# A first expert pass with two experts of two tiles, and a new order of passes, in a two-layer mixture-of-experts kernel

**Profiler page.** One profiled execution on the slowest core, in us unless ns is written; L12 is line 12 of the kernel. 1 busy time (PEld: TensorE's weight loads), 2 busy tenths in 40 slices (PEclk: granted clock), 3 DMA queues, 4 the chain that ended last, 5 costly groups with the idle time before them and its releaser, 6 DMA issues. The chain is left out here.

```text
span 1375.6 us, 20330 instructions
## 1 busy us (share of the span) xinstructions
PE 1305.0 (95%) x8226; PEld 693.7 (50%) x8226; DVE 629.7 (46%) x1294; ACT 335.7 (24%) x574; POOL 198.4 (14%) x328
## 2 busy tenths in 40 slices
PE   6999999999999995698999999999999999999997
PEld 3555536865456331233374446888874643433332
DVE  7739645446556331121567994232643532111006
ACT  5422342434012110010346552110001111111113
POOL 4100000001000110010320307904400001010000
PEclk9999999999999998899999999999999999999999
DMA  9811110155647999999932111132036488999994
GB/s 373 358 62 62 62 61 20 46 214 216 237 176 281 360 424 425 424 422 425 376 135 101 71 61 61 62 122 77 8 136 285 153 317 342 421 392 420 391 418 194
DMA packets 43247, 316.06 MB, mean 230 GB/s; under 512 B 7166, under 2 KB 7174, under 8 KB 24208
## 3 DMA queue, kind: packets, MB, share of 16 engines
q1 hardware_dynamic: 35112, 296.34, 54.2%
q0 software_dynamic: 7584, 17.33, 3.3%
q10 hardware_dynamic: 456, 1.08, 0.2%
HBM read 302.11 MB, written 22.56 MB: 236 GB/s over the span
## 5 line engine op out<-in xcount | busy, mean ns | idle before, releaser
L2235 PE MATMUL m_ps<-store,par 128*32 128x512 f32 (+2 forms) x896 | 148.6, 594 | 0.0
L2235 PE MATMUL mix_ps<-store,par 128*32 128x512 f32 (+2 forms) x688 | 119.4, 611 | 24.7 <-DMA store<-in_gu 14.5
L1135 PE MATMUL mix_ps<-y_t,store 128*128 128x512 f32 x320 | 142.7, 599 | 0.0
L2904 PE MATMUL mix_ps<-y_t,store 128*128 128x512 f32 (+1 forms) x384 | 139.2, 521 | 1.4 <-ACT y_t L3038 1.4
L2904 PEld LDWEIGHTS mix_ps<-y_t,store 128*128 128x128 f32 x384 | 72.8, 190 | 66.0 <-issue 62.8
L1135 PEld LDWEIGHTS mix_ps<-y_t,store 128*128 128x128 f32 x320 | 59.2, 190 | 71.6 <-issue 70.7
L2129 POOL DMA_INDIRECT y_t<-x_rows,m_token x25 | 25.5, 1019 | 458.4 <-DVE m_token L2115 201.8
L2377 DVE TENSOR_TENSOR m2r_a<-m2r_a,m_ps 128x256 f32<-128x256 f32 x22 | 9.3, 421 | 171.0 <-ACT m2r_a L2298 171.0
L2235 PEld LDWEIGHTS m_ps<-store,par 128*32 128x32 f32 (+2 forms) x896 | 46.0, 119 | 81.2 <-issue 81.2
L2235 PEld LDWEIGHTS mix_ps<-store,par 128*32 128x32 f32 (+2 forms) x688 | 36.4, 121 | 90.7 <-issue 90.7
L2257 PE MATMUL m_ps<-store,m2r_a 128*32 128x512 f32 (+2 forms) x448 | 76.3, 595 | 0.6 <-ACT m2r_a L2302 0.6
(11 more groups left out here) (807 smaller groups left out, 2142.4 us busy)
## 6 DMA issues: line engine op xcount, KB each, us to landing
store<-in_gu SPq DMA_DIRECT2D x52, 2048.0 KB, 15.4
store<-in_dn SPq DMA_DIRECT2D x52, 1024.0 KB, 15.4
store<-in_w_in SPq DMA_DIRECT2D x14, 2048.0 KB, 11.0
store<-in_w_ada SPq DMA_DIRECT2D x12, 2048.0 KB, 9.1
mods<-in_gu SPq DMA_DIRECT2D x8, 2048.0 KB
store<-in_w_out SPq DMA_DIRECT2D x4, 2048.0 KB, 8.1
mods<-in_dn SPq DMA_DIRECT2D x8, 1024.0 KB
store<-y_rows SPq DMA_DIRECT2D x8, 1024.0 KB, 9.9
```

Of the source, the lines that this page charges most:

```text
L1135: last = pe.matmul(ps[:, bank_of(n), :], w[:, k, j * P:(j + 1) * P], m.a_t[:, k, :], start=(k == 0), stop=(k == KD - 1))
L2235: last = pe.matmul(ps[who, 2 + j % 2, :], xt[:, k, who], w[:, k, :], start=(k == 0), stop=(k == KD - 1))
L2904: last = pe.matmul(pz[:, n % 4, cols], w[:, k, j * P:(j + 1) * P], m.a_t[:, k, cols], start=(k == 0), stop=(k == KD - 1))
```

**Starting point.**

| what | value |
|---|---|
| median of three runs | 1373.76 us |
| the profiled execution: own time, span | 1377.37 us, 1375.6 us |
| TensorE busy | 1305.0 us (95%) |
| VectorE, ScalarE, GpSimd busy | 629.7, 335.7, 198.4 us |
| mean granted TensorE clock | 0.986 |
| HBM traffic over the span | 236 GB/s |

**Computes.**

```python
def hier_moe(h, w_router_grp, w_router_exp, w_gate, w_up, w_down):
    ...
    grp_idx = jnp.argmax(grp_logits, axis=-1)
    ...
    sel_logits = jnp.einsum('tg,tge->te', grp_onehot, exp_logits)
    top_val, top_idx = lax.top_k(sel_logits, TOP_K_IN_GROUP)
    w_k = jax.nn.softmax(top_val, axis=-1) * p_grp[:, None]
    expert_id = grp_idx[:, None] * EXPERTS_PER_GROUP + top_idx
    combine = ...                       # weight of each token for each expert, zero for the others
    def expert_step(acc, ws):
        wg, wu, wd, gate_col = ws       # 1024x256, 1024x256, 256x1024
        y = (jax.nn.silu(hf @ wg) * (hf @ wu)) @ wd
        return acc + gate_col[:, None] * y, None
```

**Patch.** The first pass now holds two experts of two tiles each (4 and 3) in place of expert 4 with four tiles, and `runs1` is laid out anew, still with 64 tiles. `of_first` is built for each of the two experts in its own columns. The down part of the sixth unit is loaded once the rows are normalised and the ranking is out, ahead of the wait for the first pass's rows; its up part stays behind that wait. Loads of the sixth unit and of those that take places freed by the first pass stay in pieces of 1,024 columns.

```diff
-    e0 = c.units[0][0]
-    assert c.base[e0] == 0 and c.cap[e0] == P
-    nth, of_first = sb("nth", [P, NT]), ...
+    first = list(dict.fromkeys(who for who, _ in c.units[0:NU] if c.base[who] < P))
+    assert sum(c.cap[e] for e in first) == P
+    nth, of_first = sb("nth", [P, len(first), NT]), ...
...
-            pe.wait_ge(first_hot, t + 1)
+            pe.wait_ge(first_hot, len(first) * (t + 1))
...
-            st.link(dve.tensor_copy(nth[:, t0:t1], pr[:, t0:t1, e0]))
+            for i, e in enumerate(first):
+                st.link(ts(nth[:, i, t0:t1], pr[:, t0:t1, e], float(c.base[e]), None, ALU.add))
             for t in range(t0, t1):
-                ts(of_first[:, t, :], c.row_of[:], nth[:, t:t + 1], both[:, t, e0:e0 + 1], ALU.is_equal, ALU.mult).then_inc(first_hot, 1)
+                for i, e in enumerate(first):
+                    s = slice(c.base[e], c.base[e] + c.cap[e])
+                    ts(of_first[:, t, s], c.row_of[:, s], nth[:, i, t:t + 1], both[:, t, e:e + 1], ALU.is_equal, ALU.mult).then_inc(first_hot, 1)
...
+        n = NU - 1
+        if c.units[n][0] >= c.F:
+            sp.wait_ge(x.order_r, 1)
+        job = job_of(n)
+        sp.wait_ge(x.a_ready, 2 * NT)
+        if c.gate is not None:
+            sp.wait_ge(x.kept, 1)
+        load_down(sp, m, c, n, job)
+        for t in range(NT):
+            sp.wait_ge(x.rows_in[t], 16)
         sp.wait_ge(x.tr, 1)
-        if c.units[NU - 1][0] >= c.F:
-            sp.wait_ge(x.order_r, 1)
-        for n in range(NU - 1, NU):
-            load_up(sp, m, c, n, job_of(n))
-            load_down(sp, m, c, n, job_of(n))
+        load_up(sp, m, c, n, job)
...
-        runs1 = [(4, 4), (3, 3), (r(15), 1), (2, 3), (r(16), 1), (1, 3), (r(17), 1), (0, 3), (r(18), 1), (r(19), 1), (r(3), 3)]
-        runs1 += [(r(9), 2), (r(10), 2), (r(20), 1), (r(21), 1), (r(22), 1), (r(23), 1), (r(24), 1), (r(2), 3), (r(11), 2), (r(12), 2)]
-        runs1 += [(r(7), 2), (r(0), 4), (r(8), 2), (r(5), 2), (r(6), 2), (r(25), 1), (r(4), 3), (r(13), 2), (r(14), 2)]
-        runs1 += [(r(26), 1), (r(1), 3)]
+        runs1 = [(4, 2), (3, 2), (2, 3), (r(16), 1), (1, 3), (r(17), 1), (0, 3), (r(18), 1), (r(21), 1), (r(22), 1), (r(23), 1), (r(24), 1)]
+        runs1 += [(r(9), 2), (r(10), 2), (r(11), 2), (r(12), 2), (r(7), 2), (r(0), 4), (r(8), 2), (r(13), 2), (r(14), 2), (r(2), 4)]
+        runs1 += [(r(19), 1), (r(20), 1), (r(15), 2), (r(5), 2), (r(1), 4), (r(6), 2), (r(26), 1), (r(4), 3), (r(25), 1), (r(3), 3)]
```

More of the change, by code:

```diff
@@ L1681, in mix_and_route @@
     first_hot, half = sem("fhot"), sem("half")
+    x.kept = kept
     a_done, chosen, own_t = x.exps, x.chosen, sem("ownt")
@@ L1708, in mix_and_route @@
     dest = sb("dest", [P, 1, NS])
-    e0 = c.units[0][0]
-    assert c.base[e0] == 0 and c.cap[e0] == P
-    nth, of_first = sb("nth", [P, NT]), m.t_row[:].rearrange("p (t n) -> p t n", t=NT)
+    first = list(dict.fromkeys(who for who, _ in c.units[0:NU] if c.base[who] < P))
+    assert sum(c.cap[e] for e in first) == P
+    nth, of_first = sb("nth", [P, len(first), NT]), m.t_row[:].rearrange("p (t n) -> p t n", t=NT)
     x.hs, x.h, x.ht = a[1][:, 256:512], a[1][:, 512:768], a[1][:, 768:1024].rearrange("p (k n) -> p k n", k=2)
-    x.rows_buf, x.h_buf = a[0], a[1]
+    x.rows_buf, x.h_buf, x.a_ready, x.rows_in = a[0], a[1], a_ready, rows_in
     key, pick, hit = sb("key", [NE, NE]), sb("pick", [NE, NE]), sb("hit", [NE, NE])
@@ L1754, in sync @@
                 sp.dma_start(c.x_rows[t * P:(t + 1) * P, :], a[t]).then_inc(rows_in[t], 16)
-        for t in range(NT):
-            sp.wait_ge(rows_in[t], 16)
     def gpsimd(pool):
@@ L1938, in scalar @@
         act.wait_ge(rank, NT)
-        act.wait_ge(first_hot, NT)
+        act.wait_ge(first_hot, len(first) * NT)
         act.activation(rk[:], pr, ACT.Copy).then_inc(rk_r, 1)
```

**Predicted.** The prediction took the first block's experts to be bound by the loads of their weights. From 1373.76 us it took 4.6 us for the filled DMA gap and added 0.4 us for VectorE: 1369.6 us, range 1365.5 to 1374.8.

**Outcome.** The edit hardly moved the run time (-0.16%).

The changed kernel takes 1371.50 us, the median of 20 runs (1369.77 to 1377.22), against 1373.86 us before (20 runs): ratio 0.9984, 95% interval 0.9978 to 0.9990. That is 0.16% or 2.4 us less by the medians, with an interval of 1.4 to 3.0 us: faster, by about half of what was forecast. The ratios further down leave out three executions of the experiments that ran far slower than the others of their kernel (1788, 3458 and 4739 us).

What follows compares the result with a forecast made beforehand.

Steps and rivals of the forecast that it cites:

- the loads bound the stretch: First block's experts: from 510 to 530 us DMA is full at 421 GB/s while TensorE works 7.57 of 20 us.
- DMA idle time at its start: Ahead of the load-bound stretch, each microsecond of idle DMA engines, once filled, should come off the end.
- the stretch ends about one pass after the last load: About 26 units of 3 MB must come after the first pass; experts' work ends about one pass after the last.
- The gap of 1.92 MB: Between 448 and 460 us, DMA left 1.92 MB unmoved against 421 GB/s; 3 MB queued at about 441 us saves 4.6 us.
- The early down part: Sixth place's down load starts only about 5 us sooner; what it vacates falls idle before 441 us; benefit nothing.
- the new order only moves waits: Last two passes call for as many new units as in the old order, so TensorE's earlier waits only move.
- VectorE's extra work: Ahead of the first pass, two half blocks and a second column of places instead of one: 0.4 us later.
- The way to slower: Expert 3 or 4 exceeds 64 tokens, so an extra tile runs behind the passes: about 1387 us in all.
- The likeliest case: Whole kernel faster by over 0.2%, given chance 0.62.
- the case that was given 0.21: Whole kernel's time within 0.2% of the time before, given chance 0.21.

**Why the prediction was half right.**

The main cause of the measured gain is the second unit that is queued when the first pass ends. The first pass frees two places instead of one, the DMA engines no longer fall idle between the end of the first pass and that of the second, and the fifteenth pass, one of the last that wait for weights, comes 3.4 to 4.5 us sooner after the first gather (196.0 and 195.0 us in two profiles of the changed kernel, 199.5 us before). VectorE takes about 1.1 us of it back, since it builds two half blocks for each token tile ahead of the first pass. With one block of 128 columns again (and the second expert's rows of the first pass left out) the first gather came 1.14 us sooner and the kernel took 0.9978 times the time of the kernel before; with the second unit held back besides until the second pass's up products are done, 1.0009 times (1.0000 to 1.0019), and the way to the fifteenth pass was again 199.5 us. So the queued second unit is worth 0.31% or 4.3 us, uncertain by some 2 us by the two intervals. The changed kernel beside the latter took 0.9987 times.

Point by point:

- That the loads bound the stretch, and that DMA idle time at its start is what can be won, was right. That the stretch ends about one pass after the last load was near: the last wait for weights is the fifteenth or the sixteenth pass's, and from the end of the sixteenth's it takes 15.6 us to the end of the passes, in which TensorE waits 1.2 us for VectorE. The gain carries through, as these waits move with the loads.
- The gap of 1.92 MB, forecast at 4.6 us, was filled: its four stretches moved 408 to 442 GB/s. It brought 4.3 us by the runs, within whose uncertainty the forecast lies. Single profiles scatter around it: to the fifteenth pass it takes 199.5 to 200.1 us where one unit follows the first pass and 193.6 to 196.0 us where two do. In the first profile 0.47 MB less than before was moved in the 8 us from 440 to 448 us (330 and 348 GB/s against 397 and 392), but this was no loss: the early down part had been moved ahead of it, and with that part put back the way took 195.1 us, as in the changed kernel.
- The early down part, forecast at nothing, brings nothing: with it put back the ratio was 0.9985 against 0.9984.
- That the new order only moves waits held nearly for this order, but not for the reason given, two new units in each of the last two passes. An order near the old one that also has two in each cost 10 us more: its eleventh pass needs 62 of 78 MB and holds up the work behind it on TensorE for 7.7 us. In this change the fifteenth pass stands behind 69 MB, as before. With the second unit held back and one block again, what is left of the change cost 0.09% or 1.2 us (0 to 2.6), which the forecast had put at nothing; which part of it costs that, if any does, stays open.
- VectorE's extra work was forecast at 0.4 us and is 1.1 us: by so much the first gather came sooner with one block of 128 columns again. This is the term that was mis-sized most. The forecast took the last token tile's block alone, and for it 0.4 us was right (0.39 us more by the durations); the three tiles ahead of it stand on the same path and were left out (0.77 us more). Splitting costs that much because a block of half the columns takes 0.24 us and not half of 0.29 us. The Trainium skill (VectorE: DVE Perf Modes, section on the TRN2 errata) states that ops with SBUF sources pay a fixed cost per instruction; the two durations agree.
- The way to slower, an extra tile for expert 3 or 4, did not come about: TensorE runs none of the instructions for extra tiles in the trace of the changed kernel.

So 4.6 - 0.4 = 4.2 us was forecast. By the runs, each step uncertain by 1 to 2 us, 4.3 us were won, VectorE took 0.8 us back (0.9978 against 0.9984; the profiles say 1.1 us), and what is left of the change cost 1.2 us: 2.3 us, against the 2.4 us by the medians. The likeliest case, with a chance of 0.62, was a gain above 0.2%; the measured gain is 0.16% and falls into the case that was given 0.21.

**What to carry to other kernels.**

Where a stretch is bound by loads, look for the moment when the queue runs dry at its start, and ask which buffer comes free too late; a second buffer freed at the same moment was worth about the transfer time of the hole here (4.6 us reckoned, 4.3 us by the runs). Count, for each step of an in-order engine, how much must have been loaded before it, because one step that must wait for many loads holds up all the work behind it, as in the order that cost 10 us. When an operation on the path is split, price it as operations, over all of its repetitions on the path and not at its last one.

**What the runs showed of the hardware.**

The granted clock of TensorE fell in one profile and not in others on the same instructions: with the second place held back it stood at 0.5 from 428 to 432 us, ahead of an edit that acts later, and the first gather came 3.9 us later; TensorE's longest wait in that stretch was 1.45 us, as in the changed kernel's profile, where the clock stayed at 1.00. After a wait of 3.60 us for the fifteenth pass it stood at 0.50 for 6 us in the profile of before. After 3.02 us it stood at 1.00 in the changed kernel's second profile, and the pass's up products took 7.07 us; after 2.89 us, with the second place held back, they took 8.77 us, with the clock at 0.50 for a part of them. Differences of 2 to 4 us between single profiles of this kernel can therefore be the clock's.
